# Memory cross-attention of a decoder trunk: the last value tiles in another order, weighted sums in two banks, no filler products

## The diff under test

Pieces 6 and 7 of `mv` no longer go piece by piece over both tiles: both pieces of tile 0 are done first, then both of tile 1. `MPV` is now two steps, one for each head slot, each with a bank of its own: the sums over memory tile 0 for both, then those over tile 1 for head slot 0, then for head slot 1. ACT copies each bank in an instruction of its own. `mo0` waits for the first copy at piece 0 and for the second at piece 2. The three constant products after `MPV` are gone.

```diff
-STEPS += [("MPV",), ("constant", 1, 3)]
+STEPS += [("MPV", 0), ("MPV", 1)]
...
                 elif kind == "MPV":
                     src = full(step)
-                    act.activation(mo_t[:, :, :], src[:, 0:256].rearrange("p (h n) -> p h n", h=2),
-                                   ACT.Copy).then_inc(read(step, "ACT"), 1)
+                    act.activation(mo_t[:, step[1], :], src[:, 0:P], ACT.Copy).then_inc(read(step, "ACT"), 1)
...
+            def memory_sums(h, m):
+                for s in range(SIDES):
+                    ss = slice(s * OWN, (s + 1) * OWN)
+                    head = 2 * s + h
+                    mm = pe.matmul(bank[use[("MPV", h)][0]][:, ss], mv[:, m, head * P:(head + 1) * P], probs_t[:, 0, 2 * h + m, ss],
+                                   start=m + s == 0, stop=m == NM - 1, skip_group_check=True)
+                return mm
+
+            def memory_tile(m, i):
+                n = NUMBER[("mv", i)]
+                ms = slice(m * P, (m + 1) * P)
+                return product(bank[use[("mv", m)][0]][:, 0:WIDTH[n]], (mem_t[:, i, 0, ms], mem_t[:, i, 1, ms]), halves(n), False,
+                               i == KD - 1)
...
+                if name == "mv" and i == KD - 2:
+
+                    memory_tile(0, i)
+                    return
+                if name == "mv" and last:
+                    memory_tile(0, i).then_inc(full(("mv", 0)), 1)
+                    memory_tile(1, i - 1).then_inc(w_used, 1)
+                    memory_tile(1, i).then_inc(full(("mv", 1)), 1)
+                    return
...
-                    elif i == 0 and name == "mo0":
-                        pe.wait_ge(*taken(("MPV",), "ACT"))
+                    elif i % 2 == 0 and name == "mo0":
+                        pe.wait_ge(*taken(("MPV", i // 2), "ACT"))
...
+                elif kind == "MPV" and step[1] == 0:
+                    claim(("MPV", 0))
+                    claim(("MPV", 1))
+                    pe.wait_ge(*taken(("MPT",), "ACT"))
+                    pe.wait_ge(*taken(("mv", 0), "ACT"))
+                    for h in range(2):
+                        memory_sums(h, 0)
+                    pe.wait_ge(*taken(("mv", 1), "DVE"))
+                    memory_sums(0, 1).then_inc(full(step), 1)
                 elif kind == "MPV":
-                    dst = claim(step)
-                    pe.wait_ge(*taken(("MPT",), "ACT"))
-                    for m in range(NM):
-                        pe.wait_ge(*taken(("mv", m), "DVE" if m else "ACT"))
-                        for h in range(2):
-                            for s in range(SIDES):
-                                ss = slice(s * OWN, (s + 1) * OWN)
-                                head = 2 * s + h
-                                mm = pe.matmul(dst[:, h * P + s * OWN:h * P + (s + 1) * OWN], mv[:, m, head * P:(head + 1) * P],
-                                               probs_t[:, 0, 2 * h + m, ss], start=m + h + s == 0, stop=m == NM - 1,
-                                               skip_group_check=True)
-                    mm.then_inc(full(step), 1)
+                    memory_sums(1, 1).then_inc(full(step), 1)
```

## The program it belongs to

```python
def _memory_cross_attention(xn, mem, mem_g, w_mq, w_mkv, w_mo):
    b, s, _ = xn.shape
    m = mem.shape[1]
    q = (xn @ w_mq).reshape(b, s, H_MEM, MEM_HD)
    kv = (_rmsnorm(mem, mem_g) @ w_mkv).reshape(b, m, H_MEM, 2 * MEM_HD)
    k, v = kv[..., :MEM_HD], kv[..., MEM_HD:]
    sc = jnp.einsum('bqhd,bmhd->bhqm', q, k).astype(jnp.float32) * (MEM_HD ** -0.5)
    p = jax.nn.softmax(sc, axis=-1).astype(v.dtype)
    o = jnp.einsum('bhqm,bmhd->bqhd', p, v).reshape(b, s, MEM_WIDTH)
    return o @ w_mo

def _swiglu(xn, w_gate, w_up, w_down):
    return (jax.nn.silu(xn @ w_gate) * (xn @ w_up)) @ w_down
```

## Baseline

| what | value |
|---|---|
| time, median of 2 runs | 221.99 us (221.83 to 222.15) |
| time of the profiled execution | 221.58 us |
| its span, slowest core (core 3) | 220.0 us |
| spans of the 8 cores | 218.6 to 220.0 us |
| PE busy | 210.8 us (96%) |
| PE in the chain that ended last | 92% |
| DVE, ACT busy | 89.6 us, 78.7 us |
| HBM read | 62.62 MB |

### Its profile

The page is one execution under the profiler, slowest core; times in us unless marked ns, Lnnn a source line. Parts: engine busy times, 40 slices in busy tenths (PEclk is TensorE's granted clock), DMA queues, the critical chain, the costliest instruction groups (busy, mean ns, idle before and its releaser), DMA issues.

```text
span 220.0 us, 4403 instructions; the slowest of 8 cores (218.6 to 220.0 us)
## 1 busy us (share of the span) xinstructions
PE 210.8 (96%) x1388; PEld 142.3 (65%) x1388; DVE 89.6 (41%) x177; ACT 78.7 (36%) x166; POOL 20.1 (9%) x53
## 2 busy tenths in 40 slices
PE   6799999999999999999999999999999999999990
PEld 2599878765677788786499787775333334456660
DVE  0389774953863867356355353411101001010101
ACT  4488763072565585223364152221030020400002
POOL 6730006003010000010000301000000000000000
PEclk9999999999999999999999999999999999999998
DMA  5899999999999898977999999999999999999801
GB/s 98 222 306 315 303 344 312 300 331 344 323 329 331 268 275 211 311 257 215 294 266 310 340 279 339 348 325 329 269 333 304 343 334 337 337 329 311 299 13 48
DMA packets 19797, 63.16 MB, mean 287 GB/s; under 512 B 2368, under 2 KB 3392, under 8 KB 19776
## 3 DMA queue, kind: packets, MB, share of 16 engines
q1 hardware_dynamic: 19520, 62.23, 89.7%
q0 software_dynamic: 176, 0.52, 0.9%
q10 hardware_dynamic: 80, 0.13, 0.2%
HBM read 62.62 MB, written 0.26 MB: 286 GB/s over the span
## 4 chain that ended last, share of the span: by engine, by line
PE 92%; DMA 3%; ACT 1%; DVE 1%; issue 1%; SPq 1%; ACTq 0%; DVEq 0%
PE bank L1276 37%; PE bank L1268 14%; PE bank L1270 13%; PE bank L1269 13%; PE bank L1283 5%; DMA x_raw<-in_xt 3%; PE bank L1510 2%; PE bank L1474 2%; PE bank L1487 1%; PE bank L1571 1%; PE bank L1450 1%; PE bank L1290 0%; PE bank L1386 0%; PE bank L1555 0%; ACT mv L812 0%
## 5 line engine op out<-in xcount | busy, mean ns | idle before, releaser
L966 DVE SCALAR_TENSOR_TENSOR w_halves<-w_raw,gains,w_halves 128x256 fp32r<-128x256 f32 (+2 forms) x34 | 19.5, 584 | 13.0 <-ACT w_halves L748 12.8
L1268 PE MATMUL bank<-w_halves,xt 128*128 128x296 f32 (+1 forms) x64 | 22.6, 353 | 1.6 <-DVE w_halves L966 1.6
L748 ACT ACTIVATE w_halves<-w_raw,gains 128x256 fp32r<-128x256 f32 (+2 forms) x34 | 19.3, 582 | 12.6 <-PE bank L1270 11.9
L1269 PE MATMUL bank<-w_halves,xt 128*128 128x296 f32 (+1 forms) x64 | 22.0, 344 | 0.0
L1270 PE MATMUL bank<-w_halves,xt 128*128 128x296 f32 (+1 forms) x64 | 22.0, 344 | 0.0
L654 POOL TENSOR_TENSOR stat<-stat,neg_half 128x1 f32<-128x1 f32 (+3 forms) x8 | 6.2, 778 | 113.4 <-DVE stat L1237 37.6
L1276 PE MATMUL bank<-w_raw,h_t 128*64 128x512 f32 (+2 forms) x76 | 16.4, 540 | 0.0
L1097 DVE SCALAR_TENSOR_TENSOR hidden<-bank,stat,silu 128x512 f32<-128x512 f32 (+1 forms) x3 | 2.1, 706 | 32.6 <-PE bank L1276 32.6
L1268 PEld LDWEIGHTS bank<-w_halves,xt 128*128 128x128 f32 x64 | 12.2, 190 | 3.5 <-issue 2.2
L1268 PE MATMUL bank<-xt,w_halves 128*128 128x512 f32 x32 | 13.4, 418 | 0.0
L1269 PEld LDWEIGHTS bank<-w_halves,xt 128*128 128x128 f32 x64 | 12.1, 188 | 1.3
(11 more groups left out here) (274 smaller groups left out, 407.9 us busy)
## 6 DMA issues: line engine op xcount, KB each, us to landing
w_raw<-in_w SPq DMA_DIRECT2D x40, 512.0 KB, 12.7
late_x<-in_w SPq DMA_DIRECT2D x20, 512.0 KB, 10.2
w_raw<-in_w SPq DMA_DIRECT2D x13, 384.0 KB, 13.4
late_km<-in_w SPq DMA_DIRECT2D x6, 512.0 KB, 14.0
late_vm<-in_w SPq DMA_DIRECT2D x6, 512.0 KB, 13.1
late_halves<-in_w SPq DMA_DIRECT2D x6, 512.0 KB, 15.0
late_mem<-in_w SPq DMA_DIRECT2D x5, 512.0 KB, 11.1
x_raw<-in_xt SPq DMA_DIRECT2D x8, 256.0 KB, 7.0
```

Source lines behind the costliest of these rows:

```text
L748: act.activation(halves(n)[0], raw(n), ACT.Copy, scale=gains[:, g:g + 1]).then_inc(w_hi, 1)
L966: dve.scalar_tensor_tensor(lo, raw(n), gains[:, g:g + 1], hi.bitcast(F32), ALU.mult, ALU.subtract).then_inc(w_lo, 1)
L1268: pe.matmul(dst, lhs[0], rhs[0], start=first, stop=False, skip_group_check=True)
L1269: pe.matmul(dst, lhs[0], rhs[1], start=False, stop=False, skip_group_check=True)
```

## A guess before measuring

TensorE was taken to set the time from the last memory-values product to the end; mo0 starting 0.7 to 0.95 us earlier was summed as 0.8 us, so 221.99 - 0.8 = 221.2 us, range 220.7 to 221.8.

## On the chip

Change in run time: -0.43%.

The changed kernel took 221.55 us (median) against 222.62 us for the kernel before, timed again beside it; the ratio is 0.9957, with a 95% interval of 0.9937 to 0.9977, so about 0.95 us less (0.5 to 1.4 us). The medians hold a few executions in which the cores of a die ran at a lower clock; the ratio leaves them out.

What follows compares the result with a forecast made beforehand.

Steps and rivals of the forecast that it cites:

- earlier start of `mo0`: From the last memory-values product to the first mo0 product: mo0 starts 0.7 to 0.95 us earlier, taken as 0.8 us.
- TensorE sets the time: From mo0 to the end TensorE is busy throughout, so a microsecond won before mo0 reaches the end whole unless weights come late.
- a tenth late: At mo0 pieces 2 and 3: head 1's copy ends before they need it, or a tenth of a microsecond late.
- 0.46 us is won ahead of the sums: After the last memory-values product: tile 0 completes three products earlier, so sums begin at 146.54 instead of 147.00 us.
- 0.23 us is lost to DVE's eviction: Between the sums of tiles 0 and 1: TensorE, done at 147.53 us, waits for DVE's unmoved eviction till about 147.76.
- the 0.49 us of the forecast: Head 0's sums over tile 1: from about 147.76 us, after DVE's eviction, to completion near 148.25.
- The first copy starts near 148.4 us: ACT's half-width copy ahead of mo0: starts near 148.4 us, costs perhaps 0.27 instead of 0.38; mo0 begins between 148.85 and 149.1.
- the 0.13 us that it names: Time from the end of ACT's eviction to TensorE's start, applied also to the wait after DVE's eviction.
- The clock stays up without the filler: At TensorE's gaps before mo0: granted clock stays at 1.00, as it did past gaps of the same size in the trace.
- the rival: Clock falls to its lower level for a few microseconds of mo0 and first gate pieces, ending near 224 us; no separate chance.

## Looking back

### Why the prediction was right, and where its sum was off

The forecast was 0.8 us less, from an earlier start of `mo0`. The measured ratio of 0.9957 (0.9937 to 0.9977) means 0.5 to 1.4 us less, and the traces show `mo0` 0.67 us earlier with respect to the products ahead of it, on every core. The direction, the place and the path were right. The earlier start of `mo0` was sized a little too high: 0.7 to 0.95 us were forecast and 0.67 us came. That the absolute time of 221.55 us lies in the forecast range of 220.7 to 221.8 us owes something to luck. The forecast subtracted from 221.99 us, the median of two executions of the kernel before, whose median over 28 executions was 222.62 us. The medians differ by 1.07 us, of which the traces account for 0.67 us ahead of `mo0` and 0.05 us behind it; together 0.72 us, which lies within the 0.5 to 1.4 us; for the rest no cause is shown.

**The main cause.** `mo0` starts when ACT's copy of the sums has reached it. Two banks by head let the first copy start while the sums of the second head still run, and halve its width. With two banks, no filler and the old order of the tiles the copy started 1.74 instead of 2.19 us after DVE's eviction and took 0.28 instead of 0.38 us: the stage from that eviction to `mo0` shrank from 2.93 to 2.38 us, 0.55 us of the 0.67 us. The order of the tiles gives the other 0.12 us (2.38 to 2.26 us), and no more than that when it is done alone (2.93 to 2.81 us at best). Taking the filler out gives nothing when it is done alone (2.92 to 2.93 us), but must go with the rest: put back into the changed kernel, it costs 0.29 us (2.55 us). So the 0.55 us belongs to the two banks together with the missing filler; two banks with the filler and the old order were not run.

**TensorE sets the time, so a gain before `mo0` reaches the end whole: right.** `mo0` to the end took 70.17 to 70.23 us before and 70.06 to 70.32 us after. TensorE was busy for all 46.00 us from 154 to 200 us on core 3 in both traces, with the DMA engines full (a share of 1.01 and 1.00), and waited for no weights. The second copy, which the forecast allowed to be a tenth late, ended 0.09 us after `mo0` began and held nothing up. From `mo0` to the start of the last addition to the residual it was 64.33 to 64.37 us before and 64.27 to 64.34 us after; why this is a little shorter stays open.

**0.46 us is won ahead of the sums, then 0.23 us is lost to DVE's eviction: right in kind, and mis-sized.** The gap from the last product's start to the first sum went from 0.69 to 0.23 us, as forecast. But only 0.12 us of the 0.46 us arrived at `mo0`, not 0.23 us, since DVE's eviction of the other tile did not move. This is the term that was mis-sized. The forecast took half of the 1.97 us of the sums for eight of their sixteen instructions, which is 0.123 us for each; they start every 0.11 us, and the rest of the 1.97 us is the length of the last one (0.28 us). So the first eight were over sooner and TensorE lost more to DVE. Behind DVE's eviction the four instructions of the first head need about 3 x 0.11 + 0.28 = 0.61 us by these figures, not the 0.49 us of the forecast, and the first copy started 1.62 us after the start of DVE's eviction, not 1.52 us. That is 0.10 us of the 0.13 us between the forecast and the measured start of `mo0` (149.01 us for the forecast of 0.8 us, 149.14 us measured, on the kernel before's clock of core 3).

**The first copy starts near 148.4 us and takes 0.27 us, and `mo0` begins between 148.85 and 149.1 us: a gap without a source.** This leaves 0.18 to 0.43 us from the copy's end to `mo0`, and the forecast of 0.8 us leaves 0.34 us, but the forecast names nothing that takes this time; the 0.13 us that it names is what passed between ACT's eviction and the sums. Ahead of `mo0` the gap was 0.36 us in the kernel before, where both ends could be read (149.07 + 0.38 = 149.45 us, and `mo0` at 149.81 us), and 0.35 us in the changed one. So the middle of the forecast had the size right without a reason, and its lower end was out of reach. The reason was shown by a run of the changed kernel in which TensorE waited for the copy last, after the weights and the bank: the gap fell to 0.14 us and the stage to 2.04 us. The Trainium skill, "Advanced Engine Details and Errata", section "Network/Comms", gives 50 to 100 ns for a sequencer's read of a semaphore; here two met waits cost 0.21 us, 0.105 us each if they share it equally, a little over it.

**The clock stays up without the filler: right for this change, for a reason that was only half seen.** The forecast leaned on the clock of 1.00 behind gaps of 0.46 and 0.19 us in the kernel before. The changed kernel idles for 0.24 and 0.28 us there and stayed at 1.00 on all cores of its trace. But the rival was real: with the filler alone taken out of the old kernel, TensorE idled for 0.84 us ahead of `mo0`, the granted clock of one core in each of two profiles fell to 0.50 for over 3 us, that core lost 1.7 us, and the kernel was slower, 1.0047 (1.0006 to 1.0087). The forecast had priced such a fall at almost 3 us ("would end near 224"); 1.7 us on the core that it hits is what it cost. 0.50 is the lower of the two levels, 1.2 GHz. The Trainium skill, "TensorE: Matmul & The Clock Gate", section "What's actually happening", says that "the default state is throttled, and activity releases the throttle"; the trace agrees in so far as idleness preceded both falls, but seven of eight cores had the same idleness and kept 1.00. So the filler had a use in the old kernel, and the split copy did two things: it started `mo0` earlier, and it shortened the gap that the filler had covered. In the timed executions of the changed kernel 5 of 208 cores still had a mean clock of 0.985 or less, against 9 of 64 for the old kernel without filler and 1 of 168 for the kernel before; where in the execution they fell is not known.

### What to carry to other kernels

Look for what the next product really waits for: here a copy, so giving it its first half early, with the filler gone, was worth 0.55 us, while starting the sums 0.46 us earlier was worth 0.12 us, because another eviction stood next in line. Filler work in the shadow of a wait cost nothing here and held the clock; take it out only together with the wait, and then look at the granted clock of every core, since a fall on one core of eight hardly shows in a single time. Where several waits stand ahead of a product, put the one that is met last at the end; here that was worth 0.21 us ahead of `mo0` in the trace, too little for the times to show.

### What the runs showed of the hardware that was not expected

- Ahead of a product of TensorE two waits that were already met cost 0.21 us when they stood behind the deciding wait, and nothing that the trace shows when they stood ahead of it (0.35 us against 0.14 us from copy to product, eight cores each).
- The granted clock fell to 0.50 for over 3 us, behind gaps of 0.30 and 0.84 us, on one core of eight in each of two profiles, both times within 0.5 us of the start of `mo0`, while the other seven had the same gaps and kept 1.00. What picks the core was not tried. Behind gaps of 0.24 and 0.28 us no core of the changed kernel's trace fell.
- A group's busy time divided by its count overstates the pitch of short products: 1.97 us for 16, but a start every 0.11 us; this was 0.1 us of error in a sum of 0.8 us.
